# Moving the SBUF places of the expert weights and the order of ScalarE's work at the router in a two-block transformer kernel

### What does this kernel compute?

```python
def first_block(x, ...):
    h = h + short_conv_mixer(rms_norm(h, g), w_in, conv_w, w_out)
    h = h + swiglu_ffn(rms_norm(h, g), w13, w2)          # D_FF 2816
    h = h + mla_mixer(rms_norm(h, g), ...)
    h = h + swiglu_ffn(rms_norm(h, g), w13, w2)
    return rms_norm(h, final_norm_g)
...
def hier_moe(x, w_group, b_group, w_expert, b_expert, w_gate, w_up, w_down):
    g_idx = argmax(x @ w_group + b_group)                # one of 8 groups
    top_val, top_idx = lax.top_k(e_logits_of_group, 2)   # two of its 8 experts
    gate = g_w * softmax(top_val)
    ...
    h = silu(xb @ w_gate[e]) * (xb @ w_up[e])            # 1024 -> 512
    y = y.at[slot_tok].add((h @ w_down[e]) * slot_gate)  # 512 -> 1024
```

### What does the change do?

It has these parts.

- The buffers are laid out anew. All whole places of expert weights start at multiples of 512 bytes; before they started at multiples of 128 (the ring and the kept place at 128 bytes above a multiple of 512). The three `w_split` places are 192 bytes behind the ring's grid and each start at an odd multiple of 64 bytes; before, `slot_start` chose the odd or even multiple for each unit by the table `still`. The second copy of the activations, `xU`, 64 bytes behind `xT`, is gone.
- Six units of the second input projection hold 512 columns of half the rows instead of 256 columns of all rows: 24 matmuls of 512 columns for each unit instead of 48 of 256.
- The loops of the feed-forward stages run all their passes in the loop; before, the last two blocks stood behind it and split the next stage's units at their own, shorter lengths.
- ScalarE makes the first `x_half` in the router's part, ahead of the exponentials and of the table load for Silu.

```diff
-SPLIT_W = 2 * UNIT + LINE
...
-    def slot_start(v, odd):
-
-        line = (split_base + 4 * v * SPLIT_W) // 64 % 2
-        return v * SPLIT_W + LINE * (line != odd)
...
+    ring = sb("ring", [P, RAW + 2 * SPLIT, UNIT])
+    raw = ring[:, 0:RAW, :]
+    sb("ring_tail", [P, W_BEHIND // 4])
+    ring_at = nc.lookup_mloc(ring).addr
+    split_at = ring_at + 4 * RAW * UNIT + W_BEHIND
+    w_split = nc.alloc_sbuf_tensor_at("w_split", [P, SPLIT, 2, UNIT], F32R, offset=split_at)
...
+    assert place_of(kept_slot) == place_of(ring) == place_of(work) == (at + 4 * X_SLOT) % 512 == 0
+    assert (at - split_at) % 512 == 192 and split_at % 128 == 64
...
-        for q in range(2):
-            block(q, base + 2 + 3 * q + FFN_LOOPS * RAW, 2 * FFN_LOOPS + 2 + q)
...
         def halves(unit, b, q):
-            outs = [[bank(b + tt, 256, 256 * q)] for tt in range(TT)]
-            by_token(pe, u + unit, outs, xU, range(KD), KD, 256, 256, True, True).then_inc(s("used"), 1)
+            outs = [[bank(b + tt)] for tt in range(TT)]
+            by_token(pe, u + unit, outs, xT, range(4 * q, 4 * q + 4), 4, 512, 512, q == 0, q == 1).then_inc(s("used"), 1)
...
+    def x_half(act, quad):
+        act.wait_ge(s("x_first"), quad + 1)
+        for k in range(4):
+            last = act.activation(xstat[:, k, :], bank(3, P, P * k), ACT.Copy, scale=col("norm2", k))
+        last.then_inc(s("xa"), 1)
...
         turned(1, 2)
         turned(1, 3)
+        x_half(act, 0)
         for tt in range(TT):
             m = 40 * tt
             act.wait_ge(s("gmax"), tt + 1)
...
         def one_round(r):
             g = r * NE
-            x_half(r * QUADS)
+            if not isinstance(r, int):
+                x_half(act, r * QUADS)
             gu_out((r, 0), 0, 0)
```

More of the change, by code:

```diff
@@ L48 @@
 SPLIT = 3
-LINE = 16
-SPLIT_W = 2 * UNIT + LINE
+RING = RAW + 2 * SPLIT
 SCRATCH = 2048
-KEPT_AT = SCRATCH + 128
-RING_AT = KEPT_AT + 2 * UNIT * 4
+W_BEHIND = 192
+X_SLOT = 32
 U_CONV = 0
@@ L168, in sb @@
         return nc.alloc_sbuf_tensor(name, shape, dt)
-    kept_slot = sb("kept_slot", [P, 2, UNIT])
[L172 to L178, removed]
-    def slot_start(v, odd):
-        line = (split_base + 4 * v * SPLIT_W) // 64 % 2
-        return v * SPLIT_W + LINE * (line != odd)
[L185 to L192, removed]
+    cst = sb("cst", [P, NCONST])
+    wr = sb("wr", [P, KD, NG + NE])
+    rb = sb("rb", [P, T])
+    up = sb("up", [16, 2, 256])
+    rowp = sb("rowp", [P, 2 * AD + NG + NE])
+    behind = -(-(nc.lookup_mloc(cst).addr + 4 * CONST["causal"][0]) // 32) * 32
+    assert behind + 8 * D <= nc.lookup_mloc(rowp).addr + 4 * (2 * AD + NG + NE)
+    late_consts, frow = (nc.alloc_sbuf_tensor_at(name, [P, D], F32, offset=behind + 4 * D * q) for q, name in enumerate(("late_consts", "frow")))
+    pcol = sb("pcol", [P, NROWS])
+    words = sb("words", [P, 8], I32)
+    pos_i, rounds_i = words[:, 0:TT], words[:, TT:TT + 1]
+    kept_slot = sb("kept_slot", [P, 2, UNIT])
+    ring = sb("ring", [P, RAW + 2 * SPLIT, UNIT])
[4 more added lines that the diff above has]
+    w_split = nc.alloc_sbuf_tensor_at("w_split", [P, SPLIT, 2, UNIT], F32R, offset=split_at)
+    whole = nc.alloc_sbuf_tensor_at("whole", [P, SPLIT, 2, UNIT], F32, offset=split_at)
+    w_raw = nc.alloc_sbuf_tensor_at("w_raw", [P, RAW, UNIT], F32R, offset=ring_at)
     def pair_part(q, half):
@@ L199, in pair_part, with place_of @@
         v = (U_WOUT + q - 2) % SPLIT
[L200 to L210, removed]
+        return w_split[:, v, half, :], whole[:, v, half, :]
+    top_i = sb("top_i", [P, 32], U32)
+    tiny = sb("tiny", [P, 16])
+    x_slots = sb("x_slots", [P, 4 * UNIT + X_SLOT])
+    at = nc.lookup_mloc(x_slots).addr
+    xS_hi, xS_lo, xT_hi, xT_lo = (nc.alloc_sbuf_tensor_at(name, [P, KD, T], F32R, offset=at + 4 * UNIT * q)
+                                  for q, name in enumerate(("xS_hi", "xS_lo", "xT_hi", "xT_lo")))
     WORK = 14336
     work = sb("work", [P, WORK])
[L213 to L218, removed]
+    h = sb("h", [P, TT, D])
+    small = sb("small", [P, 248])
+    def place_of(x):
+        return nc.lookup_mloc(x).addr % 512
+    assert place_of(kept_slot) == place_of(ring) == place_of(work) == (at + 4 * X_SLOT) % 512 == 0
+    assert (at - split_at) % 512 == 192 and split_at % 128 == 64
     aT_hi = xS_hi[:, 0:4, :].rearrange("p (s f) t -> p s f t", s=2)
@@ L278, in split_hi @@
             act.wait_ge(s("used"), num(u - SPLIT + 1, i))
-        act.activation(part(u, 0, 0, n), raw[:, u % RAW, 0:n], ACT.Copy).then_inc(s("hi_done"), 1)
+        act.activation(w_split[:, u % SPLIT, 0, 0:n], raw[:, u % RAW, 0:n], ACT.Copy).then_inc(s("hi_done"), 1)
     def split_lo(dve, u, n, i=None):
         dve.wait_ge(s("hi_done"), num(u + 1, i))
-        dve.tensor_tensor(part(u, 1, 0, n), raw[:, u % RAW, 0:n], part(u, 0, 0, n).bitcast(F32), ALU.subtract).then_inc(s("raw_read"), 1)
+        dve.tensor_tensor(w_split[:, u % SPLIT, 1, 0:n], raw[:, u % RAW, 0:n],
+                          w_split[:, u % SPLIT, 0, 0:n].bitcast(F32), ALU.subtract).then_inc(s("raw_read"), 1)
     def lo_half(dve, u, half):
         n = size[u] // 2
-        at = n * half
+        at = slice(n * half, n * half + n)
         dve.wait_ge(s("hi_done"), u + 1)
-        return dve.tensor_tensor(part(u, 1, at, n), raw[:, u % RAW, at:at + n], part(u, 0, at, n).bitcast(F32), ALU.subtract)
+        return dve.tensor_tensor(w_split[:, u % SPLIT, 1, at], raw[:, u % RAW, at], w_split[:, u % SPLIT, 0, at].bitcast(F32), ALU.subtract)
     def first_hi(act):
@@ L293, in first_hi @@
         act.wait_ge(s("first_half"), 16)
-        act.activation(part(0, 0, 0, half), raw[:, 0, 0:half], ACT.Copy).then_inc(s("first_hi"), 1)
+        act.activation(w_split[:, 0, 0, 0:half], raw[:, 0, 0:half], ACT.Copy).then_inc(s("first_hi"), 1)
         act.wait_ge(s("raw_full0"), 16)
-        act.activation(part(0, 0, half, half), raw[:, 0, half:UNIT], ACT.Copy).then_inc(s("hi_done"), 1)
+        act.activation(w_split[:, 0, 0, half:UNIT], raw[:, 0, half:UNIT], ACT.Copy).then_inc(s("hi_done"), 1)
     def first_lo(dve):
@@ L300, in first_lo @@
         dve.wait_ge(s("first_hi"), 1)
-        dve.tensor_tensor(part(0, 1, 0, half), raw[:, 0, 0:half], part(0, 0, 0, half).bitcast(F32), ALU.subtract)\
+        dve.tensor_tensor(w_split[:, 0, 1, 0:half], raw[:, 0, 0:half], w_split[:, 0, 0, 0:half].bitcast(F32), ALU.subtract)\
             .then_inc(s("first_lo"), 1)
         dve.wait_ge(s("hi_done"), 1)
-        dve.tensor_tensor(part(0, 1, half, half), raw[:, 0, half:UNIT], part(0, 0, half, half).bitcast(F32), ALU.subtract)\
+        dve.tensor_tensor(w_split[:, 0, 1, half:UNIT], raw[:, 0, half:UNIT], w_split[:, 0, 0, half:UNIT].bitcast(F32), ALU.subtract)\
             .then_inc(s("raw_read"), 1)
@@ L312, in weights @@
             return tuple(pair_part(u - U_WOUT, half)[0].rearrange("p (k c) -> p k c", k=k) for half in range(2))
-        return tuple(part(u, half, 0, k * c).rearrange("p (k c) -> p k c", k=k) for half in range(2))
+        v = u % SPLIT
+        return (w_split[:, v, 0, 0:k * c].rearrange("p (k c) -> p k c", k=k),
+                w_split[:, v, 1, 0:k * c].rearrange("p (k c) -> p k c", k=k))
     def passes(pe, out_ap, stat_hi, stat_lo, mov_hi, mov_lo, first, last):
@@ L362, in program @@
     xS = (xS_hi, xS_lo)
-    xU = (xU_hi, xU_lo)
     ACC = [[bank(4), bank(5)], [bank(6), bank(7)]]
@@ L386, in ffn_unit @@
         return packed(f"ffn{n}_units", j * 3 + kind)
-    def conv_out_unit(j):
-        return U_CONV + (4 * j + 6 if j < JC - 1 else N_CONV - 1)
     mla_units = [packed(name, q) for name, qs in (("dq_units", range(2)), ("dkv_units", range(2)), ("uq_first_units", [0]), ("uq_rope_units", [0]),
@@ L394, in program @@
     wout_units = [packed("wout_units", q) for q in range(4)]
[L397 to L403, removed]
     size = [0] * U_MOE
@@ L678, in conv_act, with conv_out_unit @@
                 rope_tables_act(act)
+    def conv_out_unit(j):
+        return U_CONV + (4 * j + 6 if j < JC - 1 else N_CONV - 1)
     def conv_dve(dve):
@@ L742, in program @@
     FG = 4096
-    FFN_LOOPS = (JF - 3) // 2
     def ffn_pe(pe, n, base):
@@ L796, in ffn_act @@
         a_hi(0, 1, None)
[L797 to L804, removed]
-            for q in range(2):
-                block(q, base + 2 + 3 * q, i * 2 + (2 + q), i)
-        for q in range(2):
-            block(q, base + 2 + 3 * q + FFN_LOOPS * RAW, 2 * FFN_LOOPS + 2 + q)
+        with act.Fori(0, (JF - 1) // 2) as i:
+            for q in range(2):
+                u = base + 2 + 3 * q
+                split_hi(act, u + SPLIT, UNIT, i)
+                gate(i * 2 + (2 + q))
+                a_hi((1 + q) % 2, i * 2 + (2 + q), u, i)
+                split_hi(act, u + SPLIT + 1, UNIT, i)
+                split_hi(act, u + SPLIT + 2, size[u + SPLIT + 2], i)
     def ffn_dve(dve, n, base, gain, prev):
@@ L848, in ffn_dve @@
         a_lo(0, 1)
[L849 to L857, removed]
```

(59 more changed lines are left out.)

9 lines of the change are left out of this document (removed).

### What does the profiler show before the change?

The page is one execution under the profiler, slowest core; times in us unless marked ns, Lnnn a source line. Parts: engine busy times, 40 slices in busy tenths (PEclk is TensorE's granted clock), DMA queues, the critical chain, the costliest instruction groups (busy, mean ns, idle before and its releaser), DMA issues.

```text
span 1602.5 us, 29916 instructions
## 1 busy us (share of the span) xinstructions
PE 1298.8 (81%) x12872; PEld 980.7 (61%) x12872; DVE 541.1 (34%) x911; ACT 444.0 (28%) x760; POOL 61.3 (4%) x84
## 2 busy tenths in 40 slices
PE   8999999999999999999676667666766667666665
PEld 7989999878999998866343334333333334333332
DVE  6666555776655578641000001001010010010001
ACT  5454443655444356522011011011011011011101
POOL 3000000001000025000000000000000000000000
PEclk9999999999999999999888899899888989899887
DMA  9555554443555536499999999999999999999997
GB/s 358 200 178 184 183 205 142 165 145 144 185 183 201 182 120 261 184 420 428 426 430 431 430 430 431 430 431 429 431 430 431 430 431 429 431 430 431 430 430 296
DMA packets 46216, 519.41 MB, mean 324 GB/s; under 512 B 5583, under 2 KB 5844, under 8 KB 8660
## 3 DMA queue, kind: packets, MB, share of 16 engines
q1 hardware_dynamic: 44928, 517.34, 79.2%
q0 software_dynamic: 896, 0.99, 0.2%
q10 hardware_dynamic: 340, 0.35, 0.1%
HBM read 517.61 MB, written 1.05 MB: 324 GB/s over the span
## 4 chain that ended last, share of the span: by engine, by line
DMA 49%; PE 45%; DVE 3%; ACT 2%; issue 1%; SPq 0%; POOL 0%; ACTq 0%; POOLq 0%; DVEq 0%
DMA work<-in_moe_units 49%; PE ps L317 11%; PE ps L319 11%; PE ps L318 11%; PE ps L2270 5%; PE ps L2261 1%; PE ps L1008 1%; DVE w_split L283 1%; PE ps L1007 0%; ACT w_split L279 0%; PE ps L496 0%; DVE xT_lo L576 0%; PE ps L1709 0%; DMA work<-in_conv_w 0%; PE ps L2304 0%
## 5 line engine op out<-in xcount | busy, mean ns | idle before, releaser
L2481 DVE TENSOR_TENSOR work<-ps,work 128x128 f32<-128x128 f32 x64 | 18.7, 292 | 739.5 <-ACT work L2395 739.5
L283 DVE TENSOR_TENSOR w_split<-raw,w_split 128x2048 fp32r<-128x2048 f32 (+3 forms) x101 | 227.6, 2256 | 93.7 <-ACT w_split L279 92.5
L317 PE MATMUL ps<-xT_hi,w_split 128*128 128x256 f32 x912 | 253.6, 278 | 1.9 <-DVE xT_lo L576 1.9
L319 PE MATMUL ps<-xT_hi,w_split 128*128 128x256 f32 x912 | 252.9, 277 | 0.0
L318 PE MATMUL ps<-xT_lo,w_split 128*128 128x256 f32 x912 | 252.8, 277 | 0.0
L279 ACT ACTIVATE w_split<-raw 128x2048 fp32r<-128x2048 f32 (+3 forms) x105 | 195.6, 1866 | 148.3 <-PE ps L319 148.2
L2261 PE MATMUL ps<-split,work 128*32 128x256 f32 x1920 | 138.5, 438 | 80.7 <-DMA split<-in_moe_units 80.7
L317 PEld LDWEIGHTS ps<-xT_hi,w_split 128*128 128x128 f32 x912 | 171.2, 188 | 3.8 <-issue 2.8
L318 PEld LDWEIGHTS ps<-xT_lo,w_split 128*128 128x128 f32 x912 | 171.4, 188 | 0.9
L319 PEld LDWEIGHTS ps<-xT_hi,w_split 128*128 128x128 f32 x912 | 171.3, 188 | 0.0
L2261 PEld LDWEIGHTS ps<-split,work 128*32 128x32 f32 x1920 | 63.0, 122 | 150.0 <-DMA split<-in_moe_units 106.6
(11 more groups left out here) (390 smaller groups left out, 1785.4 us busy)
## 6 DMA issues: line engine op xcount, KB each, us to landing
split<-in_moe_units SPq DMA_DIRECT2D x90, 2048.0 KB, 27.0
raw<-in_moe_units SPq DMA_DIRECT2D x34, 2048.0 KB, 26.9
raw<-in_ffn_units SPq DMA_DIRECT2D x66, 1024.0 KB, 4.8
x_slots<-in_moe_units SPq DMA_DIRECT2D x32, 2048.0 KB, 26.0
work<-in_moe_units SPq DMA_DIRECT2D x32, 2048.0 KB, 27.0
raw<-in_conv_units SPq DMA_DIRECT2D x15, 1024.0 KB, 11.7
raw<-in_win_units SPq DMA_DIRECT2D x9, 1024.0 KB, 4.9
raw<-in_wo_units SPq DMA_DIRECT2D x4, 1024.0 KB, 5.0
```

The source lines that it names most:

```text
L283: dve.tensor_tensor(part(u, 1, 0, n), raw[:, u % RAW, 0:n], part(u, 0, 0, n).bitcast(F32), ALU.subtract).then_inc(s("raw_read"), 1)
L317: pe.matmul(out_ap, stat_hi, mov_hi, start=first, stop=False, skip_group_check=True)
L319: return pe.matmul(out_ap, stat_lo, mov_hi, start=False, stop=last, skip_group_check=True)
L2481: dve.tensor_tensor(astat[par], bank(b, 256).rearrange("p (c s j m) -> p c s j m", c=2, s=2, j=2)[:, :, 1, :, :], wk(SI, 128).rearrange("p ...
```

### How long did it take before?

| what | value |
|---|---|
| median of 3 runs | 1604.56 us |
| profiled execution, its own time | 1604.41 us |
| its span in the profile | 1602.5 us |
| TensorE, VectorE, ScalarE busy | 81%, 34%, 28% of the span |
| weights of experts (192 doubles of 2 MB), in the chain | 49% DMA, 45% TensorE |
| ScalarE's four copies at the router (L2384) | 1.12 us from 702.72 us |
| VectorE's mean for the low part of a unit (L283) | 2256 ns |
| ScalarE's mean for the high part of a unit (L279) | 1866 ns |

### What was expected?

TensorE was taken to bound the kernel to about 674 us, the expert-weight stream from there; 1604.6 - 1.0 + 0.3 gave about 1604 us, leaned to 1603 for a faster stream, range 1596 to 1608.

### Did it help?

Run time went down by 0.51%.

The changed kernel took 1596.24 us (median of 5 runs, 1595.96 to 1596.90) against 1604.53 us for the kernel before (5 runs beside it): 8.3 us less, a ratio of 0.9949 with a 95% interval of 0.9935 to 0.9962. The profiled execution has a span of 1594.4 us, against 1602.5.

A forecast was written before the change was run, and what follows sets the result against it.

The forecast's parts named there:

- ScalarE's order: At the router, copies ahead of exponentials and table load: first expert about 1.3 us earlier, gain 1 us at most.
- What sets the end: Whole kernel: TensorE sets the pace up to about 674 us, then the expert-weight stream runs at 430 GB/s without real pause.
- Wide matmuls: Second input projection: 512 columns take 0.235 us against 0.116 for 256, so half as many gives nothing that counts.
- Whole loops: Stage changes: two units split at full length, up to 0.5 us on ScalarE and VectorE, mostly hidden: plus 0.3 us.
- Positions in the dense stages: Dense operands keep an odd distance in 64-byte lines in most stages: 0, with 2 us either way.
- strongest way to the other side: Dense 670 us: new fixed places make splits or matmuls slower by 0.7%, 5 us; end at 1609 us.
- Positions of the expert slots: Expert stream: slots at multiples of 512 bytes remove no idle time at 430 GB/s and DMA share 1.01: 0.
- other way: Expert stream: half a per cent of rate over 930 us gives 1599 us.

### Why was the prediction right on the direction and short on the size?

The time was forecast at 1603 us, a little faster, with a range of 1596 to 1608; it is 1596.24, 0.24 us inside the edge of the range. A change of at most 0.2% was given the highest chance, 0.53, and it is 0.5%. The range held the time, the sum did not: two of its terms were taken as zero, and they are most of the result. That the range reached far enough is in part luck, as the forecast knew of no place that was slow: it had "2 us either way" for the dense stages and, as a rival, a guess of half a per cent for the stream.

**The main cause.** Where buffers lie in SBUF. The profiled executions differ by 8.1 us, and their traces put them in four stretches: 4.1 in the dense stages; 1.0 between the router and double 41 of the stream (a double is a load of 2 MB of expert weights), of which 0.7 are ScalarE's order; 1.65 in the stream from double 41 to 185, where packets of 16 KB took 611.0 ns and no longer 612.3 on average; and 1.4 from there to the end, of which no run tells how much is layout, as that stretch took 47.4 to 48.5 us in all traces but the one before (49.3). The largest single piece is one buffer: with nothing but the third place of the split weights moved 128 bytes for the feed-forward units, the old kernel took 1601.82 us instead of 1604.5, 2.7 us less. That place started 64 bytes (in addresses modulo 512) below the activations; the two others, and all three after the change, start 192 below. At 64 bytes TensorE's 256-column matmuls start every 0.118 us and its 512-column ones every 0.233, at 192 bytes every 0.113 and 0.229.

- *What sets the end.* The forecast said that TensorE does up to about 674 us and the stream from there on, so that what the dense stages save arrives at the end. This held: they ended 4.1 us earlier, and double 12 of the stream of expert weights (counted from 0) started 4.05 us earlier.
- *ScalarE's order, 1 us at most.* This held. The first expert came 1.1 us nearer to the router's squares on ScalarE (forecast: 1.3), and with the order put back alone it was 1.1 us farther again and the kernel took 1597.71 us, 1.5 more; some 0.7 us of this is seen to arrive in the stream. As forecast the stream had little to gain: it ran at 377 GB/s at 704 us before and at 432 after.
- *Wide matmuls, nothing that counts.* This held: the forecast's rows have 0.116 us for 256 columns and 0.23 for 512 (it wrote 0.235), and with the old width put back on the new positions the stage took 0.17 us longer.
- *Whole loops, plus 0.3 us* (the feed-forward loops run all their passes, so two units of the next stage are split at full length). No such loss is seen. At the change from the first feed-forward stage to latent attention the two units that are split at full length took 1.90 and 1.92 us instead of 1.48 and 1.49 on ScalarE, and the next split that waits for TensorE still came 0.56 us earlier than before, all that had been gained up to there. The term was over-sized and should have been zero.
- *Positions in the dense stages, 0 with 2 us either way.* This step failed: the dense stages gave 4.1 us, and of them the wide matmuls made only 0.17. The odd distance in 64-byte lines was kept, and it was taken for all that counts. The distance modulo 256 or 512 counts as well: 64 bytes cost 0.2 us for each gate unit and 0.1 us for each unit of the down projection, 192 cost neither, and with weights and activations both moved up by 128 bytes the gate unit stayed at 5.46 us. It was there to be read: the kernel before needed 16.48 us for three units in the first feed-forward stage, where the down projection had the slow place, and 16.61 in the second, where the gate had it, with the same code and only the places dealt out differently. The forecast's strongest way to the other side, slower dense stages by the new places, was the right mechanism with the wrong sign.
- *Positions of the expert slots, 0.* This step failed too. The share of 1.01 and the 430 GB/s were read as "full". But two doubles in six had packets of 614.5 ns on average, not 611.0, and without them the 144 doubles from 41 to 184 took 1.65 us less and the rate is 431. With the ring of places and the kept place put 128 bytes off the grid of 512 the loss was back (1.80 us there, 1598.91 us in all). The forecast had half a per cent of rate as its other way, 5 us; 1.65 of 702 us is 0.24%. A busy share of 1 says that the engines are never idle, not that each packet is as short as it can be.

The Trainium skill, "DMA: Bandwidth & Descriptors", section "How a descriptor splits into AXI transactions", says that the first transaction of a descriptor that does not start at a multiple of 256 bytes begins at the boundary below it, and that the bytes fetched ahead of the start are unused and cost time; it puts this for reads. If writes into SBUF went the same way, which no run here shows, a place at 128 or 384 would be slower and one at 0 or 256 not. The traces agree in part: with all places at multiples of 512 no packet is longer, with the ring at 128 some are. But x_slots and work at 384, with the ring on the grid, had 611.0 ns throughout, and of the ring's four pairs of places at 128 one had 611.0 ns too, so a place's offset from the 256-byte boundary does not pick out the doubles that pay here; the measurement decides.

The Trainium skill, "SBUF — State Buffer", section "SBUF: two separate sides", says that DMA and engines use separate ports and don't contend. The trace agrees as far as TensorE's reads go: with the ring at 128 and TensorE's weights read from the kept place instead of the ring, the same doubles had the same long packets, 614.7 and 614.4 ns.

What stays open: why, with some places off the grid, two doubles of six pay and others at the same offset don't. It depends on the writes' places and not on TensorE's reads; no run told more. Also 0.5 us from latent attention and 0.5 from the second input projection, where weights and activations changed places as well, are put down to the positions without a run of their own. In latent attention the matmuls themselves show it: 24 of 256 columns, first to last, took 2.74 us before and 2.61 after, 36 others 4.12 and 3.99. Nor does any run say why the distance counts. And the dense stages of equal code differ by up to 1.5 us from one execution to the next (with TensorE's reads moved to the kept place, an edit that acts only in the expert stage, the trace was 1.49 us later at 37 us), so parts under 1.5 us are only safe where they are read from stage to stage.

### What carries over to other kernels?

When the same loop runs twice at different speeds, compare where its buffers lie before anything else: here 128 bytes of one buffer were worth 2.7 us, and the period of each place of the split weights, read from ScalarE's splits that wait for TensorE, named the place. For a stream at its limit read the single packets: the busy share was 1.01 both times and the rate 430 and 431 GB/s, while the packets named the doubles that paid; over all 190 whole doubles that makes about 2 us, an estimate from the 1.65 us over 144. And ScalarE's work that nobody waits for, a table load above all, belongs behind the copy that releases the next stage, but it is worth only as much as the stream was short at that moment.

### What did the runs show of the hardware?

- Matmuls of 256 columns with float32 operands, as this kernel makes them in three passes, started every 0.113 or every 0.118 us with 192 or 64 bytes (modulo 512) between the stationary and the moving operand in SBUF; 192 bytes at other absolute places (weights at 320 and not 192) gave 5.46 us again for a unit of 48, against 5.65 with 64 bytes. Matmuls of 512 columns started every 0.229 or every 0.233 us in the same way.
- A packet of 16 KB from HBM took 611 ns, each and every one between doubles 41 and 184, when all places stood at multiples of 512, and up to 624 ns when the ring stood 128 bytes off; x_slots and work 128 bytes off cost nothing while the ring stood on the grid. Which doubles were slow moved with the layout, from x_slots and the first ring place to the ring's places 6 to 9.
